# Attention's side pieces behind the sums, weight casts from a chunked layout in 64 pieces, values stored by head with their ones, loads in parts

## The diff under test

`w_up` comes from the host as 22 chunks in the shape of the scratch. It and `w_down` are cast in 64 pieces of 44 rows each, one pair after each unit, where before there were 16 steps of three transfers, one after every fourth unit. Values are stored by head, with their column of ones, so that a load moves whole runs; the first stage writes the ones into its value tiles once. Keys and values of a head, gate inputs and modulation weights are loaded in four parts, most of them one part every second step. On TensorE the side piece of a step stands behind its weighted sum, with the lists of steps moved by two, and VectorE takes a finished half's sums ahead of the side results of the same step. The core of the diff (semaphore counts follow the number of transfers):

```diff
...
-    k.w_up = din("w_up", [D, 2 * DFF])
+    k.w_up = din("w_up", [NCH_FF, 128, 8, 256])
...
-    k.v_scr = scr("v_scr", [NTOK, 512], BF16)
+    k.v_scr = scr("v_scr", [4, 128, NT, VW], BF16)
...
-    b.vb = [sb(f"vb{i}", [128, 512], BF16) for i in range(3)]
+    b.vb = [sb(f"vb{i}", [128, 4, VW], BF16) for i in range(3)]
...
+        if tt == 0:
+            Y.wait_ge(k.vb_ones, 3)
...
-        Y.dma_start(out=k.v_scr[tt * 128:(tt + 1) * 128, :], in_=b.vb[tt % 3][:]).then_inc(k.st_v[tt % 3], 16)
+        Y.dma_start(out=k.v_scr[:, :, tt, :].rearrange("h p w -> p h w"), in_=b.vb[tt % 3][:]).then_inc(k.st_v[tt % 3], 16)
...
+        if tt == 3:
+            G.wait_ge(k.h_done, 1)
+            for i in range(3):
+                G.memset(b.vb[i][:, :, 128:VW], 1.0).then_inc(k.vb_ones, 1)
...
-        S.activation(out=b.vb[tt % 3][:], in_=b.pv[:], func=AF.Identity).then_inc(k.v_done, 1)
+        S.activation(out=b.vb[tt % 3][:, :, 0:128], in_=b.pv[:].rearrange("p (h d) -> p h d", d=128), func=AF.Identity).then_inc(k.v_done, 1)
...
-            out += [f] if half == 1 else [f, f + 2, f + 4, f + 6] if u % 2 == 0 and sub == 0 else [f, f + 3, f + 6]
+            out += [f] if half == 1 else [f + 2, f + 4, f + 6, f + 8] if u % 2 == 0 and sub == 0 else [f + 2, f + 5, f + 8]
...
-    b.Vp = [sb(f"Vp{i}", [128, 2, 4, VW], BF16) for i in range(2)]
+    b.Vp = [sb(f"Vp{i}", [128, 4, 2, VW], BF16) for i in range(2)]
...
-    for i in range(2):
-        G.memset(b.Vh[i][:, :, 128:VW], 1.0).then_inc(k.vones, 1)
-        G.memset(b.Vp[i][:, :, :, 128:VW], 1.0).then_inc(k.vones, 1)
...
-        kk, p0 = r // 2, 64 * (r % 2)
-        for half in range(2):
-            G.dma_start(out=k.wup_scr[:, p0:p0 + 64, kk, half * 128:(half + 1) * 128].rearrange("j p n -> p j n"),
-                        in_=k.w_up[r * 64:(r + 1) * 64, half * DFF:(half + 1) * DFF].rearrange("p (j n) -> p j n", n=128)).then_inc(k.st_wc, 16)
-        G.dma_start(out=k.wdn_scr[r * 176:(r + 1) * 176, :], in_=k.w_down[r * 176:(r + 1) * 176, :]).then_inc(k.st_wc, 16)
+        G.dma_start(out=k.wup_scr.rearrange("j p k n -> (j p) (k n)")[r * 44:(r + 1) * 44, :],
+                    in_=k.w_up.rearrange("j p k n -> (j p) (k n)")[r * 44:(r + 1) * 44, :]).then_inc(k.st_wc, 16)
+        G.dma_start(out=k.wdn_scr[r * 44:(r + 1) * 44, :], in_=k.w_down[r * 44:(r + 1) * 44, :]).then_inc(k.st_wc, 16)
...
-            if u % 4 == 3 and u // 4 < 16:
-                cast_weights(u // 4)
+            if u < 64:
+                cast_weights(u)
...
-    G.wait_ge(k.st_wc, 16 * 49)
+    G.wait_ge(k.st_wc, 16 * 129)
...
-    def load_head(h):
+    def load_head(h, part):
...
-        if h >= 2:
+        if h >= 2 and part == 0:
...
-        Y.dma_start(out=b.kTh[i][:], in_=k.kT_scr[h, :, 0:TS]).then_inc(k.ld_k[i], 16)
-        for v0 in range(0, TS, 1024):
-            Y.dma_start(out=b.Vh[i][:, v0 // 128:v0 // 128 + 8, 0:128],
-                        in_=k.v_scr[v0:v0 + 1024, h * 128:(h + 1) * 128].rearrange("(t p) d -> p t d", p=128)).then_inc(k.ld_v[i], 16)
+        t0 = 1024 * part
+        Y.dma_start(out=b.kTh[i][:, t0:t0 + 1024], in_=k.kT_scr[h, :, t0:t0 + 1024]).then_inc(k.ld_k[i], 16)
+        Y.dma_start(out=b.Vh[i][:, 8 * part:8 * part + 8, :], in_=k.v_scr[h, :, 8 * part:8 * part + 8, :]).then_inc(k.ld_v[i], 16)
...
-        for t in range(2):
-            Y.dma_start(out=b.Vp[j % 2][:, t, :, 0:128],
-                        in_=k.v_scr[t0 + t * 128:t0 + (t + 1) * 128, :].rearrange("p (h d) -> p h d", d=128)).then_inc(k.ld_kvp[j % 2], 16)
+        Y.dma_start(out=b.Vp[j % 2][:], in_=k.v_scr[:, :, t0 // 128:t0 // 128 + 2, :].rearrange("h p t w -> p h t w")).then_inc(k.ld_kvp[j % 2], 16)
...
 
-    def load_h(g):
-        if g >= 2:
+    def load_h(g, part):
+        if g >= 2 and part == 0:
             Y.wait_ge(k.side_mm, gates[16 * (g - 1) - 1] + 1)
-        Y.dma_start(out=b.hTw[g % 2][:], in_=k.hT_scr[:, :, g * 512:g * 512 + 512].rearrange("c p t -> p c t")).then_inc(k.ld_h[g % 2], 16)
+        Y.dma_start(out=b.hTw[g % 2][:, 2 * part:2 * part + 2, :],
+                    in_=k.hT_scr[2 * part:2 * part + 2, :, g * 512:g * 512 + 512].rearrange("c p t -> p c t")).then_inc(k.ld_h[g % 2], 16)
 
...
 
-    def load_mod(x):
-        if x >= 1:
+    def load_mod(x, part):
+        if x >= 1 and part == 0:
             Y.wait_ge(k.macc_done, 16 * x)
         c0 = 2048 + 512 * x
-        Y.dma_start(out=b.wr[:], in_=k.w_ada.rearrange("(k p) n -> p k n", p=128)[:, :, c0:c0 + 512]).then_inc(k.ld_wr, 16)
-        if x in (0, 1, 6, 7):
+        Y.dma_start(out=b.wr[:, 2 * part:2 * part + 2, :],
+                    in_=k.w_ada.rearrange("(k p) n -> p k n", p=128)[:, 2 * part:2 * part + 2, c0:c0 + 512]).then_inc(k.ld_wr, 16)
+        if x in (0, 1, 6, 7) and part == 3:
             if x >= 1:
...
 
     stat_end = {w[3][-1]: w[1] for w in side if w[0] == "stat"}
-    load_head(0)
+    for part in range(4):
+        load_head(0, part)
     load_q(0)
...
     load_conv(0)
-    load_h(0)
+    for part in range(4):
+        load_h(0, part)
     load_q(3)
     load_conv(1)
-    load_h(1)
-    load_mod(0)
-    load_head(1)
+    for part in range(4):
+        load_mod(0, part)
     load_prompt(1)
+    later = [("h", 1, part) for part in range(4)] + [("head", 1, part) for part in range(4)]
     nx, ng, nm, no = 2, 2, 1, 0
     for n in range(NSTEP + 16):
+        if later and n % 2 == 0:
+            load_part(*later.pop(0))
         for m, w in enumerate(side):
...
-                    load_h(ng)
+                    later += [("h", ng, part) for part in range(4)]
...
-                load_mod(nm)
+                later += [("mod", nm, part) for part in range(4)]
...
-                load_head(h + 1)
+                later += [("head", h + 1, part) for part in range(4)]
...
-            return b.Vp[((q0 - TS) // TP) % 2][:, kt, h, 0:129]
+            return b.Vp[((q0 - TS) // TP) % 2][:, h, kt, 0:129]
...
         if n + 2 < NSTEP:
             scores(n + 2)
+        if n < NSTEP:
+            weighted(n)
         for m in range(len(side)):
...
                     side_part(m, p)
-        if n < NSTEP:
-            weighted(n)
...
+        if n in halves:
+            take(*halves[n])
...
-        if n in halves:
-            take(*halves[n])
...
-        "w_out": f(w_out)[0], "w_norm2": f(w_norm2)[0], "w_up": f(w_up)[0], "w_ffn_dw": f(w_ffn_dw)[0],
+        "w_out": f(w_out)[0], "w_norm2": f(w_norm2)[0], "w_up": np.ascontiguousarray(f(w_up)[0].reshape(8, 128, 2, NCH_FF, 128).transpose(3, 1, 0, 2, 4)).reshape(NCH_FF, 128, 8, 256),
+        "w_ffn_dw": f(w_ffn_dw)[0],
...
```

More of the change, by code:

```diff
@@ L977, in load_mod, with load_part @@
             Y.dma_start(out=b.brow[:], in_=k.b_ada[c0:c0 + 512].partition_broadcast(128)).then_inc(k.ld_brow, 16)
+    def load_part(kind, x, part):
+        if kind == "head":
+            load_head(x, part)
+        elif kind == "h":
+            load_h(x, part)
+        else:
+            load_mod(x, part)
     def store_conv(x):
@@ L1029, in p2_sync @@
             if kind == 0 and i % 16 == 0 and 1 <= h < 3:
-                load_head(h + 1)
+                later += [("head", h + 1, part) for part in range(4)]
             if kind == 1 and h == 0 and 1 <= (q0 - TS) // TP < 3:
                 load_prompt((q0 - TS) // TP + 1)
-    assert max(stat_end) + 15 < NSTEP + 16
+    assert max(stat_end) + 15 < NSTEP + 16 and not later
     for i in range(2):
@@ L1068, in scores @@
             if kind == 0 and i % 16 == 0:
-                T.wait_ge(k.ld_k[h % 2], 16 * (h // 2 + 1))
+                T.wait_ge(k.ld_k[h % 2], 64 * (h // 2 + 1))
             if kind == 1 and h == 0:
                 j = (q0 - TS) // TP
-                T.wait_ge(k.ld_kvp[j % 2], 48 * (j // 2 + 1))
+                T.wait_ge(k.ld_kvp[j % 2], 32 * (j // 2 + 1))
         if n == 8:
@@ L1089, in weighted @@
         if n == 0:
-            T.wait_ge(k.vones, 5)
+            T.wait_ge(k.vones, 1)
             T.wait_ge(k.ld_cv, 16 * NCT)
@@ L1112, in side_part @@
             if p == 0 and j == 0:
-                T.wait_ge(k.ld_h[g % 2], 16 * (g // 2 + 1))
+                T.wait_ge(k.ld_h[g % 2], 64 * (g // 2 + 1))
             if p == 0 and g == 0 and j % 4 == 0:
@@ L1295, in mod_op @@
         if i == 0:
-            V.wait_ge(k.ld_wr, 16 * (x + 1))
+            V.wait_ge(k.ld_wr, 64 * (x + 1))
             if x >= 2:
@@ L1934, in alloc_sems @@
     k.glu_mm, k.qkT_mm, k.sgm_done, k.rope_mul = sem("glu_mm"), sem("qkT_mm"), sem("sgm_done"), sem("rope_mul")
+    k.vb_ones = sem("vb_ones")
     k.vones, k.ld_ck, k.ld_cv, k.st_wc = sem("vones"), sem("ld_ck"), sem("ld_cv"), sem("st_wc")
```

## The computation

```python
def diff_attention(q, k, v, lam):          # 4 heads, keys 2 x 64, values 128
    s1 = einsum(q[..., :64], k[..., :64]) * 64 ** -0.5
    s2 = einsum(q[..., 64:], k[..., 64:]) * 64 ** -0.5
    return einsum(softmax(s1) - lam * softmax(s2), v)

mod = silu(c) @ w_ada + b_ada              # shift1, scale1, gate1, shift2, scale2, gate2
h = rmsnorm(x, w_norm1) * (1 + scale1) + shift1
q, k, v, u, g = split(h @ w_in)            # rope on q, k of latents
attn_out = (rmsnorm(diff_attention(q, k, v, lam)) * (1 - lam_init)) @ w_attn_proj
glu = u[..., :512] * sigmoid(u[..., 512:])
conv_out = silu(layernorm(dwconv31(glu))) @ w_conv_proj
x = x + gate1 * ((sigmoid(g[..., :1024]) * attn_out + sigmoid(g[..., 1024:]) * conv_out) @ w_out)
h = rmsnorm(x, w_norm2) * (1 + scale2) + shift2
up = dwconv3(h @ w_up)                     # 2 x 2816 channels
y = rmsnorm(x + gate2 * ((silu(up[..., :2816]) * up[..., 2816:]) @ w_down), w_final_norm)
```

## Baseline

| | |
|---|---|
| median of 3 runs | 3718.99 us (3717.51 to 3732.02) |
| profiled execution | 3716.19 us, span of its slowest core (core 2) 3714.6 us |
| spans of the eight cores | 3672.1 to 3714.6 us |
| first stage, 0 to 506 us | PE 440.35 us busy, DMA share 0.59 |
| attention, 506 to 2092 us | PE 1366.05 us, ACT 1127.77 us busy, DMA share 0.40 |
| merge and MLP, 2092 to 3714.6 us | PE 1469.88 us busy, DMA share 0.31 |
| mean granted TensorE clock, core 2 | 0.953 |

### One profiled run, no edit

One profiled execution on the slowest core, in us unless ns is written; L12 is line 12 of the kernel. 1 busy time (PEld: TensorE's weight loads), 2 busy tenths in 40 slices (PEclk: granted clock), 3 DMA queues, 4 the chain that ended last, 5 costly groups with the idle time before them and its releaser, 6 DMA issues.

```text
span 3714.6 us, 105513 instructions; the slowest of 8 cores (3672.1 to 3714.6 us)
## 1 busy us (share of the span) xinstructions
PE 3276.3 (88%) x40576; PEld 1984.3 (53%) x41048; DVE 1801.5 (48%) x3150; ACT 2148.2 (58%) x3124; POOL 1078.1 (29%) x1174
## 2 busy tenths in 40 slices
PE   7999948888888888888899699829999999998898
PEld 6555436666666666666776444314444444444443
DVE  0555214444343454333333255416766667665665
ACT  1766537676666777677777655225555555553553
POOL 0000011223131331312222266613333333333233
PEclk9999979999999999899999799959999999999899
DMA  8545493453543344633311389741111111111111
GB/s 190 150 137 159 149 175 66 92 92 86 101 84 86 89 100 95 111 64 76 82 53 37 123 277 307 244 170 41 46 63 63 63 41 46 63 52 47 36 58 40
DMA packets 306051, 376.42 MB, mean 101 GB/s; under 512 B 91886, under 2 KB 241226, under 8 KB 304730
## 3 DMA queue, kind: packets, MB, share of 16 engines
q1 hardware_dynamic: 241066, 320.31, 28.7%
q0 software_dynamic: 64496, 49.33, 9.2%
HBM read 287.03 MB, written 133.91 MB: 113 GB/s over the span
## 4 chain that ended last, share of the span: by engine, by line
PE 56%; ACT 13%; issue 12%; POOL 7%; DVE 5%; DMA 4%; SPq 1%; ACTq 0%; POOLq 0%; DVEq 0%
PE pO L1099 9%; PE pD L1737 9%; ACT PT L1200 7%; PE pX L1117 7%; PE pS L1080 7%; POOL actT L1695 6%; PE pM L55 3%; PE pa L55 3%; PE pb L55 3%; ACT ta L1829 2%; ACT ta L1808 2%; PE pX L1128 2%; PE pk L55 2%; PE pv L55 2%; PE pq L55 2%
## 5 line engine op out<-in xcount | busy, mean ns | idle before, releaser
L1200 ACT ACTIVATE PT<-pS 128x1024 bf16<-128x1024 f32 x1152 | 1109.2, 1024 | 472.8 <-PE pS L1080 470.6
L1099 PE MATMUL pO<-Vh,PT 64*128 64x129 bf16 x16384 | 669.6, 222 | 59.3 <-issue 46.0
L1099 PEld LDWEIGHTS pO<-Vh,PT 64*128 64x128 bf16 x16384 | 517.0, 97 | 210.6 <-issue 204.0
L1080 PE MATMUL pS<-qTt,kTh 64*128 64x128 bf16 x8192 | 416.0, 220 | 72.8 <-ACT PT L1200 37.3
L1695 POOL TENSOR_TENSOR actT<-ta,tb 128x510 bf16<-128x510 f32 (+2 forms) x242 | 284.1, 1174 | 482.7 <-ACT ta L1808 395.8
L1737 PE MATMUL pD<-wdn,actT 128*128 128x512 bf16 (+2 forms) x1773 | 398.1, 380 | 6.3 <-POOL actT L1695 4.6
L1891 DVE SCALAR_TENSOR_TENSOR ta<-pa,colsC,ta 128x510 f32<-128x510 f32 (+2 forms) x484 | 339.2, 701 | 107.0 <-ACT ta L1829 80.1
L1829 ACT ACTIVATE ta<-pa,colsC 128x510 f32<-128x510 f32 (+2 forms) x242 | 157.0, 649 | 377.1 <-POOL actT L1695 304.2
L1891 DVE SCALAR_TENSOR_TENSOR tb<-pb,colsC,tb 128x510 f32<-128x510 f32 (+2 forms) x484 | 337.8, 698 | 28.1 <-ACT tb L1829 1.3
L1080 PEld LDWEIGHTS pS<-qTt,kTh 64*128 64x128 bf16 x8192 | 281.0, 96 | 112.2 <-issue 111.2
L1117 PE MATMUL pX<-hTw,wg 128*128 128x512 bf16 x977 | 272.6, 390 | 53.7 <-issue 50.1
(11 more groups left out here) (186 smaller groups left out, 4643.1 us busy)
## 6 DMA issues: line engine op xcount, KB each, us to landing
xt<-xs SPq DMA_DIRECT2D x40, 512.0 KB, 5.3
g_scr<-gt SPq DMA_DIRECT2D x160, 128.0 KB, 2.4
gr<-g_scr SPq DMA_DIRECT2D x80, 256.0 KB, 7.9
x3t<-xs SPq DMA_DIRECT2D x40, 512.0 KB, 6.9
x_scr<-x1t SPq DMA_DIRECT2D x40, 512.0 KB, 5.0
xh<-x_scr SPq DMA_DIRECT2D x39, 512.0 KB
xc<-gluT_scr SPq DMA_DIRECT2D x128, 135.0 KB, 3.2
wr<-w_ada SPq DMA_DIRECT2D x8, 2048.0 KB, 13.4
```

Of the source, the lines that this page charges most:

```text
L1080: last = T.matmul(b.pS[n % 2][:, a, t * 128:(t + 1) * 128], lhsT=keys(u, nt * ss + t)[a * 64:(a + 1) * 64, :], rhs=b.qTt[u % 4][a * 64:(a ...
L1099: last = T.matmul(b.pO[:, r, a * VW:a * VW + 129], lhsT=b.PT[n % 4][64 * r:64 * r + 64, a * 512 + t * 128:a * 512 + (t + 1) * 128], rhs=va ...
L1200: S.activation(out=b.PT[n % 4][:], in_=b.pS[n % 2][:].rearrange("p a q -> p (a q)"), func=AF.Exp, scale=0.125).then_inc(k.exp_done, 1)
```

## On the chip

The edit saved 1.6% of the run time.

The changed kernel is faster: the ratio to the kernel before is 0.9844, with a 95% interval of 0.9809 to 0.9878, that is 45 to 71 us less.

A forecast was written before the change was run, and what follows sets the result against it. The prediction held that TensorE's sequence sets attention's pace, with stops beside transfers regainable. Its terms summed as 3719 - 64 - 5 + 2 = 3652 us; it predicted 3655 us, range 3610 to 3702 us.

The forecast's parts named there:

- No gain from the reordering itself, perhaps 5 us from filled waits: Attention, TensorE's order: one side piece stays between the same number of scores, so nothing from reordering, perhaps 5 us from waits.
- The feared loss of 80 us: Attention: stops stay and about 500 side pieces each delay scores by 0.16 us, ending near 3799 us; slower by over 0.5%: 0.05.
- The stops are what comes back: Attention: TensorE's stops within runs of equal matmuls, such as 4.78 us with no releaser named, can be regained.
- Casting contiguous rows and spreading them should remove most of that: Attention, weight casts: the software queue's 51864 packets fill 16% of the stage, and most of that should go.
- Six tenths of the bound, 64 us: Attention: because bytes remain, six tenths of at most 107 us was taken as the gain, 64 us.
- the bound: Attention: 842 exponentials from 506 to 1700 us would take 1087 us at the later pace, so at most 107 us returns.
- Plus 2 us for the V stores: First stage: the V stores get four times as many packets, costing 2 us at most.

## Looking back

### Why the prediction was right in size, and where it erred

The forecast was 3655 us, within 3610 to 3702, with stops of TensorE beside heavy transfers as what could be regained (its own sum gives 3652; the 3 us between are not explained). The kernel takes about 3664 us. The main cause is that the weight casts (the GpSimd queue's rounding of `w_up` and `w_down` to bf16 during attention) are issued in 64 small steps instead of 16 large ones: with that alone, in the old layout and with even more packets than before (67568 against 64496), attention fell from 1564.4 to 1522.5 us on the mean of the cores, and TensorE's stops (idle time before scores and weighted sums that the profile puts down to no releaser) from 73.5 to 39.9 us. A kernel with the new layout but still 16 steps kept 1561.4 and 65.9 us.

- **No gain from the reordering itself, perhaps 5 us from filled waits.** The cycle is as forecast: moving the side piece behind the sum leaves it between the same number of scores, and three attention steps with one side piece took 3.49 us, as before. The filled waits are real and larger than said: with only the order changed, the scores waited 37.8 us for the exponential instead of 49.0 us. What they gave in time is open: the ratio was 0.9973 (0.9929 to 1.0016), the cores of dies that kept their clock took 22 us less on their mean, and on top of the new casts attention did not get shorter. The feared loss of 80 us, one more switch of 0.16 us per side piece, did not come: from the scores before a side piece to those behind it it is 1.76 us, against 1.77.
- **The stops are what comes back.** Right in the main: with the casts alone changed, attention shortened by 36 us and the stops by 32 us. With them comes some clock, which the prediction did not count: the mean granted clock from 515 to 2030 us rose from 0.960 to 0.970.
- **"Casting contiguous rows and spreading them should remove most of that."** This step took two causes together, fewer packets and spreading; for attention only the spreading holds. Contiguous rows in 16 steps cut the packets to 19696 and left attention at 1561.4 us (the whole kernel got 0.5% faster, 0.9946, by what is not placed). Nor did the change remove most of the queue's share of the DMA engines: it fell from 16.0% to 12.5%. The V loads' 256-byte pieces did not matter for the pace either: with the values alone changed attention took 1565.0 us.
- **Six tenths of the bound, 64 us.** Too large. The bound was 107 us, what attention of core 2 would save if its stretch with casts ran at the pace of its late stretch without them. It gave back 41 us on core 2 and 33 us on the mean of the cores, three to four tenths. The bound had laid the whole difference between the two stretches to the transfers that the change touches, though all the stops of core 2 came to 80.6 us and of the mean to 73.5 us; with casts in small steps 45.1 us of them remain. Splitting the loads of heads, gate inputs and modulation weights, which the bound also counted on, moved nothing that can be measured (0.9990, 0.9947 to 1.0032).
- **Plus 2 us for the V stores, and nothing for the start of attention.** The values as a whole gained, and that hid the error above. On core 2 four loads with 256-byte runs held the SyncE queue for 12.07 us ahead of the first queries; in long runs they held it for 3.29 us. Attention starts 10 us earlier on the mean of the cores. The stores, in four times as many packets, cost nothing that shows: with the values alone changed, the first of those loads was issued at 477.94 us instead of 477.69.

So the sum came out partly by luck, through errors of opposite sign: 64 + 5 - 2 = 67 us were forecast; 33 us of pace and 10 us of start, less 3 us in the stages behind, make 40 us on the mean span. By the ratio of the executions it is 45 to 71 us, and what lies between is not placed.

Why a saturated set of DMA engines stops TensorE was argued, not shown. Stops fall inside runs of equal matmuls, the one at 1109.9 us after two of 16, so missing data is unlikely. The instruction queue q8 moved 4.18 MB in 255 packets from 510 to 2090 us, 16.4 KB each, and a fetch that waits behind a burst would look like this. By the Trainium skill ("Runtime: NRT & Kernel Launch", Instruction fetch mechanics) an engine's instructions are refilled by DMA in blocks of 16 KiB, and the cost of going from one block to the next is mostly hidden. The packet size here agrees; the stops of 73.5 us, if this is their cause, say that bursts of about 10 us uncover it. No run here varied the instruction stream, so the cause stays open.

The four parts alone multiply to 0.975, a larger gain than the 0.9844 of all together. Their intervals, up to 1.5% wide, just cover that, and the traces of the casts and the values add up in attention and its start (36 us and 10 us, 46, against 43). But the cores of dies that kept their clock took 22, 46, 27 and 3 us less with the order, the casts, the values and the loads changed alone, 98 in all, so the parts may overlap; a kernel with the casts and values but the old order, which would tell, was not run.

### What to carry to other kernels

When an engine that streams many small instructions stops in the middle of a run with no releaser, look at what the DMA engines do in the ten microseconds before, and cut background transfers into steps of a few microseconds before making them more efficient. Swapping two items in an engine's order does not shorten the cycle while the same items remain between two uses of the limiting resource: write out the cycle first, and price apart the waits that the swap may fill. At the start of a stage, small runs cost the time of the queue that issues them, and whatever is first needed should stand ahead of them.

### What was not expected of the hardware

At the start of attention on core 2 one issue of a value load with 256-byte runs (1024 keys by 128 values) held the SyncE queue for up to 5.47 us, and the four together for 12.07 us; in runs of 2112 bytes the four took 3.29 us. After a stop of 4.0 us TensorE ran on at a granted clock of 0.54 for 3.1 us, so a stop cost more than its own length. The number of packets in the casts barely mattered to TensorE: a software queue of 67568 small packets in short steps disturbed it less (39.9 us of stops) than one of 19696 in long steps (65.9 us).
